# Reordering the routing stage of a hybrid decoder layer: folds between the token turns, bias turn by alternating column quarters, gather ahead of the weights' turn

## What was changed

- The token turns are split: tokens 0 to 127 ahead of the folds, 128 to 255 behind them.
- The partial sums of squares go to another bank; ScalarE copies them, VectorE copies the logits' partial sums.
- The bias turn's two loops are exchanged, so that matmuls in a row go to different 32-column quarters.
- The first gather writes to other banks, comes ahead of the turn of the routing weights, and is copied out in two halves of one bank each; the first expert pass waits for the first half, and for the second half in its third step.
- The table of column numbers begins at 1, the positions are no longer lowered by 1, and the count is reduced straight from PSUM.

```diff
-                    last = mm(ps[EXPERTS * i:EXPERTS * (i + 1), LOGIT, TOK:2 * TOK], ones[:, 0:EXPERTS], hsq[:, 4 * g + i],
-                              start=False, stop=(g == 1), skip_group_check=True)
+                    last = mm(ps[EXPERTS * i:EXPERTS * (i + 1), COUNT, 0:TOK], ones[:, 0:EXPERTS], hsq[:, 4 * g + i],
+                              start=(g == 0), stop=(g == 1), skip_group_check=True)
...
-            for t in range(2):
+            def turn_tokens(t):
                 for k in range(KC):
                     last = turn(ps[:, Y + 2 * t + k // 4, (k % 4) * P:(k % 4 + 1) * P], u2T[:, k, t * P:(t + 1) * P], ident)
                 last.then_inc(u2_turned, 1)
 
             fold = const("fold")
+            turn_tokens(0)
             pe.wait_ge(parts_read, 1)
...
-            pe.wait_ge(parts_read, 2)
+            pe.wait_ge(logit_read, 1)
...
             last.then_inc(logit_folded, 1)
-
-            for a in range(4):
-                for j in range(4):
+            turn_tokens(1)
+
+            for j in range(4):
+                for a in range(4):
                     last = mm(ps[EXPERTS * a:EXPERTS * (a + 1), BIAS, j * P:(j + 1) * P],
                               ident.rearrange("p (i j) -> p j i", j=4)[:, j], b_gu_quarter[:, a], start=True, stop=True)
...
+            def gather_rows(bank, k):
+                for t in range(2):
+                    last = mm(ps[:, bank + k // 4, (k % 4) * P:(k % 4 + 1) * P], u2tok[:, t, k * P:(k + 1) * P], sel[:, t],
+                              start=(t == 0), stop=(t == 1))
+                return last
...
-                pe.wait_ge(xe_ready, n + 1)
-                if not (isinstance(n, int) and n == 0):
-
+                if isinstance(n, int) and n == 0:
+                    pe.wait_ge(half_ready, 1)
+                else:
+                    pe.wait_ge(xe_ready, n + 1)
                     pe.wait_ge(up_biased, n)
                 for i in range(4):
+                    if i == 2 and isinstance(n, int) and n == 0:
+                        pe.wait_ge(xe_ready, 1)
...
+            pe.wait_ge(u2tok_ready, 2)
+            pe.wait_ge(sel_ready, 1)
+            for k in range(KC):
+                last = gather_rows(DOWN, k)
+                if k == 3:
+                    last.then_inc(half_gathered, 1)
+            last.then_inc(gathered, 1)
             pe.wait_ge(wgt_ready, 1)
             for t in range(2):
                 last = turn(ps[0:EXPERTS, WT, t * P:(t + 1) * P], wgt[:, t], ident)
             last.then_inc(wgt_turned, 1)
-            pe.wait_ge(u2tok_ready, 2)
-            pe.wait_ge(sel_ready, 1)
+
             pe.wait_ge(bias_ready, 1)
-            gather()
-
             pe.wait_ge(wgtT_ready, 1)
...
-            A(part_sq, ps[:, LOGIT, TOK:2 * TOK], ACT.Copy).then_inc(parts_read, 1)
-            act.wait_ge(parts_read, 1)
-            A(part_logit, ps[:, LOGIT, 0:TOK], ACT.Copy).then_inc(parts_read, 1)
+            A(part_sq, ps[:, COUNT, 0:TOK], ACT.Copy).then_inc(parts_read, 1)
...
+            dve.wait_ge(logit_done, 1)
+            V.tensor_copy(part_logit, ps[:, LOGIT, 0:TOK]).then_inc(logit_read, 1)
...
-            link(V.tensor_copy(top8f, top8i))
-            i32 = const("iota")[:, 0:EXPERTS].rearrange("p (a b e) -> p a b e", a=1, b=1)
+            link(V.tensor_scalar(top8f, top8i, 1.0, None, ALU.add))
+            i32 = const("from_1")[:, 0:EXPERTS].rearrange("p (a b e) -> p a b e", a=1, b=1)
...
-            V.tensor_copy(count, ps[:, COUNT, 2 * EXPERTS:3 * EXPERTS])
-            link(V.tensor_scalar(posm, posm, -1.0, None, ALU.add))
...
-            columns_read(0)
+            dve.wait_ge(half_gathered, 1)
+            V.tensor_copy(xeT[:, 0:4].rearrange("p c s -> p (c s)"), ps[:, DOWN]).then_inc(half_ready, 1)
+            dve.wait_ge(gathered, 1)
+            V.tensor_copy(xeT[:, 4:8].rearrange("p c s -> p (c s)"), ps[:, DOWN + 1]).then_inc(xe_ready, 1)
```

More of the change, by code:

```diff
@@ L79, in _const_layout @@
     for name, n in (("ones", P), ("ident", P), ("heads2", P), ("halves", 2), ("eps", 1), ("eps64", 1), ("slopes", 2 * HEADS), ("fold", EXPERTS),
-                    ("tri", P), ("iota", TOK), ("alibi", SCW), ("decay", RH * TOK), ("decay_meta", RH * TOK)):
+                    ("tri", P), ("from_1", TOK), ("alibi", SCW), ("decay", RH * TOK), ("decay_meta", RH * TOK)):
         CONST_COLS[name] = (at, n)
@@ L123, in constants @@
     put("tri", (p[:, None] < p[None, :]) * 1.0)
-    put("iota", np.broadcast_to(np.arange(TOK)[None], (P, TOK)))
+    put("from_1", np.broadcast_to(np.arange(1, TOK + 1)[None], (P, TOK)))
     near = np.where(p[:, None] >= p[None, :], -(p[:, None] - p[None, :]), MASKED)
@@ L196, in build @@
         last_m_i = cut(r_rq, rt + 314, (1,)).bitcast(I32)
-        count = cut(r_rq, rt + 316, (EXPERTS,))
         root_tok, r_tok = (cut(r_rq, rt + 348 + 2 * i, (2,)) for i in range(2))
@@ L293, in build @@
         u2_turned, u2tok_ready = sem("u2_turned"), sem("u2tok_ready")
-        parts_read, h_folded, logit_folded = sem("parts_read"), sem("h_folded"), sem("logit_folded")
+        parts_read, logit_read = sem("parts_read"), sem("logit_read")
+        h_folded, logit_folded = sem("h_folded"), sem("logit_folded")
         logit_done, top_ready, route_exp = sem("logit_done"), sem("top_ready"), sem("route_exp")
@@ L301, in build @@
         gathered, xe_ready = sem("gathered"), sem("xe_ready")
+        half_gathered, half_ready = sem("half_gathered"), sem("half_ready")
         raw_copied, gu_turned, gate_read = sem("raw_copied"), sem("gu_turned"), sem("gate_read")
@@ L671, in _ @@
             mm(ps[:, COUNT, 2 * EXPERTS:3 * EXPERTS], ones, chosen[:, 1], start=False, stop=True).then_inc(counted, 1)
+            def gather_rows(bank, k):
[3 more added lines that the diff above has]
+                return last
             def gather():
                 for k in range(KC):
-                    o = ps[:, GATE + k // 4, (k % 4) * P:(k % 4 + 1) * P]
-                    for t in range(2):
-                        last = mm(o, u2tok[:, t, k * P:(k + 1) * P], sel[:, t], start=(t == 0), stop=(t == 1))
+                    last = gather_rows(GATE, k)
                 last.then_inc(gathered, 1)
@@ L1181, in _ @@
             link(V.scalar_tensor_tensor(posm, pos, 1.0, chosen, ALU.add, ALU.mult))
-            V.tensor_copy(count, ps[:, COUNT, 2 * EXPERTS:3 * EXPERTS])
-            link(V.tensor_scalar(posm, posm, -1.0, None, ALU.add))
             def select(lap, rnd):
                 place = posm[:, :, bass.ds(2 * lap, 2)]
-                col = const("iota")[:, bass.ds(CAP * rnd, CAP)]
+                col = const("from_1")[:, bass.ds(CAP * rnd, CAP)]
                 V.tensor_tensor(sel.rearrange("p t (x s) -> p t x s", x=2),
@@ L1261, in _ @@
             V.tensor_scalar(wgt[:, 1], wgt[:, 1], wrec[:, 1:2], None, ALU.mult).then_inc(wgt_ready, 1)
-            link(V.tensor_reduce(n_max, count, AX.X, ALU.max))
+            link(V.tensor_reduce(n_max, ps[:, COUNT, 2 * EXPERTS:3 * EXPERTS], AX.X, ALU.max))
             link(V.tensor_scalar(n_over, n_max, float(CAP), 16.0, ALU.is_gt, ALU.mult))
```

## The program it belongs to

```python
h = h + merged @ w_out[layer]
u = rms_norm(h, ffn_norm_gain)          # 256 tokens x 1024
logits = u @ w_router + b_router        # 32 experts
top_logit, top_idx = lax.top_k(logits, 4)
top_w = jax.nn.softmax(top_logit)
# for each expert e, over the rows that chose it:
gu = xb @ w_gate_up[e] + b_gate_up[e]
gate, up = jnp.split(gu, 2, axis=-1)
gate, up = jnp.minimum(gate, 7.0), jnp.clip(up, -7.0, 7.0)
act = (up + 1.0) * gate * jax.nn.sigmoid(1.702 * gate)
y = act @ w_down[e] + b_down[e]         # scaled by top_w, added to h
```

## The kernel as it stood

| | |
|---|---|
| median of 3 runs | 1299.7 us (1297.99 to 1301.95) |
| the profiled execution's own time | 1300.82 us |
| its span | 1299.0 us |
| PE / DVE / ACT busy | 1196.8 / 304.8 / 134.9 us (92 / 23 / 10%) |
| DMA | 446.29 MB, mean 344 GB/s; 428 to 430 GB/s in nearly all of the last 27 of 40 slices |
| chain that ended last | PE 57%, DMA 38%, DVE 2% |
| DMA rate in 350 to 370 us | 77 GB/s (share 0.18) |
| granted TensorE clock in 350 to 370 us | 0.83 of full |

### Profiler output for the unedited kernel

The page is one execution under the profiler, slowest core; times in us unless marked ns, Lnnn a source line. Parts: engine busy times, 40 slices in busy tenths (PEclk is TensorE's granted clock), DMA queues, the critical chain, the costliest instruction groups (busy, mean ns, idle before and its releaser), DMA issues.

```text
span 1299.0 us, 14499 instructions
## 1 busy us (share of the span) xinstructions
PE 1196.8 (92%) x5929; PEld 655.9 (50%) x5929; DVE 304.8 (23%) x557; ACT 134.9 (10%) x269; POOL 0.2 (0%) x4
## 2 busy tenths in 40 slices
PE   7999999999998989898989889898989889898988
PEld 6877777888744434242434434242434334242433
DVE  1154322312203213030312213030312213030313
ACT  2233211100201101000000101000000101010001
POOL 0000000000000000000000000000000000000000
PEclk9999999999999999999999999999999999999999
DMA  9622232326666999999999999999999999999995
GB/s 385 269 98 97 98 130 97 121 80 261 252 249 223 430 429 428 428 429 428 428 428 430 428 428 428 428 430 428 429 428 428 428 429 429 428 428 428 429 428 241
DMA packets 35148, 446.29 MB, mean 344 GB/s; under 512 B 3856, under 2 KB 5008, under 8 KB 5424
## 3 DMA queue, kind: packets, MB, share of 16 engines
q1 hardware_dynamic: 34640, 443.63, 81.9%
q10 hardware_dynamic: 480, 2.25, 0.4%
HBM read 444.81 MB, written 1.05 MB: 343 GB/s over the span
## 4 chain that ended last, share of the span: by engine, by line
PE 57%; DMA 38%; DVE 2%; issue 1%; SPq 1%; ACT 0%; DVEq 0%; ACTq 0%
DMA ring<-in_w_down 24%; PE ps L445 20%; PE ps L702 16%; DMA ring<-in_w_gate_up 13%; PE ps L724 11%; PE ps L679 2%; PE ps L745 1%; DMA ring<-in_mix_w 1%; SPq L385 1%; PE ps L711 1%; PE ps L519 1%; PE ps L517 0%; DVE arena L1247 0%; PE ps L499 0%; PE ps L556 0%
## 5 line engine op out<-in xcount | busy, mean ns | idle before, releaser
L702 PE MATMUL ps<-ring,arena 128*64 128x512 f32 x2000 | 464.1, 610 | 44.7 <-DMA ring<-in_w_gate_up 43.3
L702 PEld LDWEIGHTS ps<-ring,arena 128*64 128x64 f32 x2000 | 153.1, 140 | 336.3 <-issue 287.5
L445 PE MATMUL ps<-arena,ring 128*128 128x256 f32 (+1 forms) x1184 | 270.4, 385 | 1.7 <-DVE arena L1131 1.1
L724 PE MATMUL ps<-ring,arena 128*64 128x512 f32 x1024 | 231.2, 604 | 35.0 <-DMA ring<-in_w_down 35.0
L445 PEld LDWEIGHTS ps<-arena,ring 128*128 128x128 f32 x1184 | 222.0, 190 | 41.5 <-issue 8.8
L724 PEld LDWEIGHTS ps<-ring,arena 128*64 128x64 f32 x1024 | 82.5, 139 | 172.4 <-issue 172.4
L1230 DVE COPY arena<-ps 128x1024 f32<-128x1024 f32 x16 | 19.6, 1225 | 473.2 <-PE ps L702 473.2
L967 ACT ACTIVATE arena<-ps 128x1024 f32<-128x1024 f32 x16 | 16.4, 1024 | 618.6 <-PE ps L702 618.6
L1223 DVE TENSOR_TENSOR arena<-ps,arena 128x512 f32<-128x512 f32 x64 | 41.1, 684 | 151.0 <-PE ps L711 151.0
L745 PE MATMUL ps<-arena 128*128 128x256 f32 (+1 forms) x256 | 62.3, 386 | 4.4 <-DVE arena L1247 3.6
L679 PE MATMUL ps<-arena 128*128 128x128 f32 x512 | 62.3, 282 | 1.5 <-DVE arena L1223 1.5
(11 more groups left out here) (179 smaller groups left out, 426.6 us busy)
## 6 DMA issues: line engine op xcount, KB each, us to landing
ring<-in_w_gate_up SPq DMA_DIRECT2D x125, 2048.0 KB, 17.1
ring<-in_w_down SPq DMA_DIRECT2D x62, 2048.0 KB, 17.1
ring<-in_mix_w SPq DMA_DIRECT2D x37, 1024.0 KB, 4.8
arena<-in_w_gate_up SPq DMA_DIRECT2D x3, 2048.0 KB, 10.0
ring<-in_w_down SPq DMA_DIRECT2D x4, 1024.0 KB, 17.9
arena<-in_consts ACTq DMA_DIRECT2D x1, 1424.0 KB, 12.2
arena<-in_xT SPq DMA_DIRECT2D x2, 544.0 KB, 5.2
out<-arena SPq DMA_DIRECT2D x4, 256.0 KB, 2.6
```

Of the source, the lines that this page charges most:

```text
L445: last = mm(ps[:, PROJ + half, 0:rhs.shape[-1]], w[:, k, half * P:(half + 1) * P], rhs, start=(k == 0), stop=(k == KC - 1))
L702: last = mm(ps[half, GATE + b], xeT[:, j, half], w[x][:, at:at + 512], start=(j == 0), stop=(j == 7))
L724: return mm(ps[halves[x], DOWN + b], e_act[:, k, halves[x]], w[:, j * D + b * 512:j * D + (b + 1) * 512], start=(k == 0), stop=(k == 7))
```

## Forecast, written ahead of the run

The routing stage was taken to hold up the stopped weight stream, with loads waiting for TensorE's first expert pass. Waits of 4.4 us (2.0 + 0.45 + 0.35 + 1.15 - 0.9 + 1.35) plus 0.5 clock gave 4.9: 1294.8 us, range 1292.5 to 1297.6.

## On the chip

About level: a run takes 0.38% less time than it did.

Over 8 runs each, the changed kernel took 1295.13 us (1291.58 to 1296.74) against 1298.89 us by the medians; the ratio estimated from the single executions is 0.9962, with a 95% interval of 0.9946 to 0.9979 (the two medians alone would give 0.9971). A later series of 7 runs gave 1294.77 us, against 1299.38 us over 18 executions of the kernel before, and a ratio of 0.9958 (0.9941 to 0.9975). So the change gained 3.8 to 4.6 us by the medians. The mean of all executions timed in the two series of the changed kernel is 1294.6 us (15 executions), that of the kernel before beside the experiments 1299.9 us (59 executions): 5.3 us by the means.

The account below looks back on a forecast made before the run.

Parts of the forecast that it names:

- The gain reaches the end undiminished: From the first expert pass on, the waits run through the same passes, then full-rate DMA, so its whole gain arrives.
- The bias turn: Routing stage, ahead of the count: four matmuls in a row on one quarter; 4.84 us to about 1.2, 2.0 us gained.
- Logits 0.45 us earlier: Routing stage: ScalarE no longer makes the second copy of 0.38 us ahead of its root's table load; 0.45 us.
- Two VectorE steps less: Routing stage, ahead of the selection: two VectorE steps go, 0.35 us gained.
- Gather ahead of the weights' turn, and its copy hidden: Before the first pass: gather not waiting for weights 1.15 us, hidden copy 1.35, turn and copy out behind it cost 0.9.
- Clock: Gather, 6.22 us at granted clock 0.50 against a mean of 3.9: part stays low, 0.5 of 2.1 us gained.
- The way to a slower kernel: First expert pass: thin work moved forward brings low clock; 20 us at half rate cost 10, so 1304 us; slower 0.03.

## Review

### Why the prediction held as a whole, and where it missed

Main cause of the outcome (3.8 to 4.6 us by the medians): less waiting on TensorE between the router and the first expert matmul. At full clock that stage needs 12.70 us after and 16.79 us before (19.45 less the 2.66 us that the low clock took), so 4.09 us, and all of it reaches the end, for 936.8 against 936.9 us follow the first expert matmul. The parts, taken out or put back one by one, add up to nearly the same: 2.02 + 0.55 + 0.33 + 1.29 = 4.19 us. Half of it or more comes from two exchanged loops: with the bias turn's loops exchanged alone in the kernel before, the count started 2.02 us earlier; with them put back in the changed kernel, the stage grew by 2.62 us.

- **The gain reaches the end undiminished.** Right. It holds although the rest is mostly DMA-bound, because the loads themselves wait for ring places that TensorE frees.
- **The bias turn: 1.2 us long, 2.0 us gained.** The gain was right (2.02 us), the length was not: 2.08 us. It cost nothing, as it still ended before the experts were chosen. Sixteen matmuls took 4.84 us on one column quarter at a time and 2.08 us in turn, a factor of 2.3. The Trainium skill ("TensorE: Matmul & The Clock Gate", section "Measured speedup vs the span model") gives 2.38 for three column tiles of 32; the trace, with four quarters and 128 columns, agrees in kind: 2.3 falls short of fourfold as the page's figure falls short of threefold.
- **Logits 0.45 us earlier, because ScalarE makes one copy less ahead of the root.** The size was near: 0.55 us, shown by putting back ScalarE's second copy and both token turns ahead of the folds. The reason was half of it. Before, ScalarE's root stood behind two things that ended 0.08 us apart: its table load (344.58 + 1.28 = 345.86) and TensorE's fold of the sums of squares (345.44 + 0.50 = 345.94), which waited behind all sixteen token turns; the root began at 345.98. With the copy gone alone the fold would have held the root where it was, so the splitting of the turns, which the prediction gave no part in this term, was needed as well. That is read from the rows; no run took the two apart.
- **Two VectorE steps less: 0.35 us.** Right: from count to selection it took 2.01 us before (351.11 to 353.12) and 1.68 us after.
- **Gather ahead of the weights' turn, and its copy hidden: 1.15 + 1.35 - 0.9 = 1.6 us.** Too much: with that part put back the kernel's stage grew by 1.29 us. The term mis-sized is the 1.15 us ahead of the gather. From the start of the selection to the gather it took 1.38 us before (353.12 to 354.50), 1.21 us with the turn in front at full clock (350.31 to 351.52) and 0.57 us without the turn (348.16 to 348.73). So 0.64 us was to be had there, 0.51 us less than forecast. Of these, 0.17 us is low clock, which made the profile before show 0.40 us from the start of the weights' turn to the gather and not 0.23 us; this was counted here and again in the clock's own term. The other 0.34 us is that the forecast left 0.23 us (1.38 - 1.15) from the start of the selection to the gather, where it takes 0.57 us in the changed kernel, since the gather must wait for the selection in any order. The rest of the term, the copy hidden less the turn behind the gather, gave 0.67 us (5.21 us from gather to first expert matmul with that part put back, 4.54 us in the changed kernel) against a forecast of 0.45 us.
- **Clock: 0.5 us of the possible 2.1.** The gather's own rows allow 6.22 - 3.9 = 2.3 us, not 2.1. In the profiles the clock gave 2.66 us: the two profiles of the changed kernel have a granted clock of 1.00 all through the stage, the two of the kernel before 6.8 us at 0.50. The averages show less, 1.2 us (5.3 us by the means less 4.1 us of waits), and about a third of the executions of the kernel before had spans too short for 6.8 us of low clock in this stage. The reason given, TensorE's idle time, was not shown: with 1.35 us of idle time ahead of the weights' turn the kernel kept the clock, and with the changed kernel's 0.95 us ahead of the gather, and only the token turns and ScalarE's second copy put back, it lost it. What brings the low clock stays open. The Trainium skill ("TensorE: Matmul & The Clock Gate", section "What's actually happening") calls the two levels, 1.2 and 2.4 GHz, the idle and the busy state of one gate; the trace shows just these two levels (0.50 and 1.00), and here the same wait fell now in one and now in the other.
- **The way to a slower kernel, low clock over the first expert pass.** It did not come: the first pass took 27.71 us before and after.

The sum came out near: 4.4 us of waits were 4.1, and 4.9 in all were 3.8 and 4.6 by the medians and 5.3 by the means. The two errors, 0.3 us too much of waits and too little of clock, partly cancel. That the time itself, 1295.13 us, lies within 0.4 us of the forecast 1294.8 is partly luck: the forecast was counted down from 1299.7 us, the median of three executions, where eight later gave 1298.89, and its part for the clock was a guess.

### What to carry to other kernels

In a stage where engines hand small pieces to one another, look for an engine that is busy with work nobody waits for yet: the bias turn was worth 2.0 us only because the count stood behind it, and a busy row does not show that. Matmuls with 32 output partitions should change the column quarter from one to the next: sixteen of them took 4.84 us in one order and 2.08 us in the other. Before a gain is put down to one engine's wait, look for a second wait that ends just ahead of it, as the table load and the fold did here, 0.08 us apart. Price a reordering at one clock: take each term's duration from a stretch at the clock it will run at, and keep the clock's part as one term of its own.

### What the runs showed of the hardware

In all eight profiles the granted clock fell from 1.00 to 0.50 for 3.4 us or 6.8 us, at nearly the same four places up to 490 us: near 24 us (in seven), 352 (in four), 400 and 480 us (in all). Where TensorE was busy throughout, 3.4 us of low clock cost about 1.7 us (938.6 against 936.9 us behind the first expert matmul, 1.63 us over the gather in two runs). The stage begins at 340.6 us without a low stretch in the start-up (the changed kernel), at 342.3 to 342.7 with one (five profiles), at 343.8 and 344.5 with two. From the first expert matmul to the end it takes 936.8 to 937.1 us with 3.4 us of low clock near 400 us (six profiles) and 938.6 us with 6.8 us (the bias turn's loops put back; the token turns and ScalarE's second copy put back). Stretches from about 480 us on, where DMA sets the pace, cost nothing that can be seen: the two profiles of the kernel before have 11 and 9 whole ones, and 936.9 us from the first expert matmul to the end both times. A single pair of profiles of this kernel can therefore differ by some 4 us without a change in the program (the start of the stage alone ranges from 340.6 to 344.5 us), as the first pair did by 2.1 us in the start-up.
